# A one-step hybrid decoder trunk: decay projection in four column groups, and one ScalarE table for logarithm and exponential

## The chip, the cores and the metric

The kernel runs on one core of one Trainium2 chip, in fp32. The metric is device time of one execution in microseconds, the median of the runs shown.

## The reference, cut to what matters

One layer of a hybrid trunk over 288 tokens: 256 of one prompt and 32 of eight sample sequences (four each), width 2048.

```python
h = rms_norm(x, g_mix)
proj = h @ w_in          # columns: a_u, a_v, qkv, z, then a_dec (8) and b_beta (8)
# mixer A: u * (tril(W_s) v + b), v layer-normed per group
# mixer B, per head of 8:
q, k = l2_norm(q), l2_norm(k)              # x * rsqrt(sum(x*x) + EPS)
beta = sigmoid(b_beta)
g = -exp(a_log) * softplus(a_dec + dt_bias)
o, s = gated_delta_rule(q, k, v, g, beta, s0)
o = rms_norm(o, g_out) * silu(z)
x = x + concat(out_a, out_b) @ w_out
x = x + hier_moe(rms_norm(x, g_ffn))       # 4 groups x 8 experts, top 1 group, top 2 experts
x = x + (p @ w_ple) * sigmoid(rms_norm(x, g_ple) @ w_ple_gate)
y = rms_norm(x, g_final)
```

Every root is computed on ScalarE as a logarithm and an exponential: `exp(-0.5 * ln(s/n + eps))`.

## The kernel before, in words

The work is one program per engine, held together by semaphores; the order on each engine is written by hand.

**Prologue.** ScalarE squares x (`rms`, L1006) and takes the root, VectorE scales the rows, TensorE transposes them, and VectorE and ScalarE write `hT`, the normalised input with the 2048 features on partitions in 16 blocks of 288 tokens. The input projection is made in pieces of 128 columns (`Projection`, L583): a piece is 16 matmuls with the weights stationary (128x128) and `hT` moving (288 columns). Each fp32 matmul leaves two records in the trace. Piece order in a head is Q, K, V, VA, U, Z; four pieces (`AHEAD`) run before head 0. ScalarE copies each finished piece out of its PSUM bank (`piece_out`, L1035), with gelu for VA and U and silu for Z; two banks alternate.
Between pieces 1 and 2 stands the decay projection (L607 to L610): three token tiles times 16 blocks, 48 matmuls with `hT` stationary and the 16 columns of `wab` moving, into columns 0 to 48 of bank 2. VectorE copies the result to `ab` (L1342), adds the bias, and with ScalarE's exponentials and one logarithm (L1060 to L1064) makes the decay `g` and beta. TensorE waits for `g` behind piece 3 (L614), takes cumulative sums, and VectorE spreads the values by head (L1376). `wab` is loaded by ScalarE's DMA queue (L1023), one of nine small loads there.

**Heads.** Eight heads, seven in a loop and the last unrolled. TensorE's work of a head is a chain of small matmuls and transposes that waits for VectorE and ScalarE; between its links it runs matmuls of the next head's pieces (`FILL`, L85: how many behind each link; `LAST_FILL` for the last head, which has only what is left of two pieces). ScalarE in a head (L1071) does: copy `csT`; silu of the convolution; squares of q and k and of the layer-norm rows; then the **first root group** (L1100 to L1103): q/k roots on 2 x 288 columns (`rstd`, L996: logarithms, then exponentials), then the small layer-norm root; copy of piece U with gelu; exponentials of the decay (L1106 to L1108); copies; piece Z with silu; the copies of the inversion levels; at the end squares of the output and the **second root group** (L1149, L1150), and the copy of piece VA of the next head with gelu. A head opens on TensorE with the transposes of VA (L638), which wait for that copy.
Only VectorE's `qk` products (L1423, L1424) and the transposes behind them (L658) wait for the q/k roots.

**Behind the heads.** SyncE starts the output weights (L443) after the stores of the last head's states. TensorE makes the output projection (`dense`, L769): token tiles stationary, 512 columns moving; the 32 sample rows as 32-wide stationary tiles in four column groups of the array (L785 to L789). Then the transposes and the router, the root of the second norm (L1211 to L1215) which VectorE's routing waits for (L1574), and the experts: 16 pairs, their weights (in chunks of 1 MB) through a ring of 12 slots, each load released by TensorE's use of the slot. Last the embedding gate and the final norm.

ScalarE evaluates a function with a table set that has to be in place; a table load (ACT_TABLE_LOAD) stands in the instruction stream where the set changes. The kernel places one by hand (L1258); the others are placed when the program is built. Nearly all ScalarE functions are issued through the helper `f`, so their line is L987; TensorE's matmuls have L553 and many transposes L556.

Of the kernel before, what the change touches and what calls it, by code (L numbers as in the profile page):

```python
# [13 lines left out]
P = 128  # L14
D_MODEL = 2048
KT = D_MODEL // P
PROMPT = 256
SEQS, SEQ_LEN = 8, 4
SAMPLE = SEQS * SEQ_LEN
TOK = PROMPT + SAMPLE  # L20
TILES = ((0, 128), (128, 128), (256, SAMPLE))
HEADS = 8
WIDTH = 1024
# [30 lines left out]
def _constants():  # L54

    a = np.arange(P)
    row, col = a[:, None], a[None, :]
    same = (row // SEQ_LEN) == (col // SEQ_LEN)
    parts = [("ident", row == col), ("triu", row <= col), ("before", row < col), ("ones", row >= 0 * col),
             ("causal", row >= col), ("strict", row > col),  # L60
             ("low0", (row % 2 == 1) & (col == row - 1))]
    for lev in range(LEVELS):
        b = 1 << lev
        parts.append((f"mt{lev}", (col // b % 2 == 1) & (row // b == col // b - 1)))
    parts += [("iota", np.broadcast_to(np.arange(CAP)[None, :], (P, CAP))),
              ("iota99", np.broadcast_to(99 + np.arange(EXPERTS)[None, :], (P, EXPERTS))),
              ("rep", row == a[None, :SAMPLE] % SEQ_LEN),
              ("seq", row // SEQ_LEN == np.arange(SEQS)[None, :]),
              ("btriu", (same & (row <= col))[:, :SAMPLE]), ("ball", same[:, :SAMPLE]),
              ("bcausal", (same & (row >= col))[:, :SAMPLE]), ("bstrict", (same & (row > col))[:, :SAMPLE]),  # L70
              ("token", row + P * np.arange(3)[None, :] - NO_ROW),
              ("last_row", np.where(row == P - 1, TOK - 1.0, NO_ROW))]
    at = 0
    for name, m in parts:
        CONSTS[name] = (at, m.shape[1])
        at += m.shape[1]
    return np.concatenate([m.astype(np.float32) for _, m in parts], axis=1)
# [5 lines left out]
AHEAD = 4  # L83
# [30 lines left out]
def trunk(nc, d, o):  # L114

    ctx = ExitStack()
    with ctx:
        def sb(name, shape, dt=F32):
            return ctx.enter_context(nc.sbuf_tensor(name, shape, dt))
# [4 lines left out]
        def sems(*names):  # L124
            return {n: sem(n) for n in names}
# [6 lines left out]
        hT = sb("hT", [P, KT, TOK])  # L132
        mixT = sb("mixT", [P, KT, TOK])
        ring = sb("ring", [P, SLOTS * SLOT])
        ps = ctx.enter_context(nc.psum_tensor("ps", [P, 8, 512], F32))

        def C(name, rows=P, cols=None):
            at, n = CONSTS[name]
            return cst[0:rows, at:at + (cols or n)]
# [19 lines left out]
        grow = sb("grow", [3 * KT, P])  # L159
        gT = sb("gT", [P, 3, KT])  # L160
        gJ = sb("gJ", [P, KT])
        wab = sb("wab", [P, KT, 2 * HEADS])
        wr = sb("wr", [P, KT, GROUPS + EXPERTS])
        rbias = sb("rbias", [P, GROUPS + EXPERTS])
        goutT = sb("goutT", [P, 1])
# [13 lines left out]
        ab = sb("ab", [P, 3, 16])  # L179
# [66 lines left out]
        ot = w(TOK)  # L246
# [51 lines left out]
        ld = sems("ld_const", "ld_x0", "ld_x1", "ld_x2", "ld_small", "ld_route", "ld_conv")  # L298
# [2 lines left out]
        norm = sems("ss_zero", "rstd", "hnorm", "tile_T", "tile_out_v", "tile_out_a")  # L301


        dec = sems("prep_mm", "prep_v", "prep_a")

        E = sems("st_ld", "w_ld", "s0_ld", "st_T", "st_in", "vaT_T", "conv_r", "cs_r", "cs_T",
                 "cs_cp", "cs_st", "va_st", "s2_st", "sn_st", "qkv_r", "sq_r", "ss_mm", "qk_r", "tok_mm", "dd_r", "D_r",
# [15 lines left out]
        w_in = d["w_in"].rearrange("l (k p) n -> p (l k) n", p=P)  # L323
# [227 lines left out]
        def _(pe):  # L551
            def mm(out, lhsT, rhs, start=True, stop=True):
                return pe.matmul(out, lhsT, rhs, start=start, stop=stop)  # L553
# [49 lines left out]
            gemm = Projection([(s, 16, s - 1 if s >= 2 else None) for s in range(AHEAD)])  # L603
            gemm.go(2 * KT)

            pe.wait_ge(ld["ld_small"], 16 * 4)
            for t, (off, n) in enumerate(TILES):  # L607
                for k in range(KT):
                    last = mm(ps[0:n, 2, t * 16:(t + 1) * 16], hT[:, k, off:off + n], wab[:, k, :], k == 0, k == KT - 1)
            last.then_inc(dec["prep_mm"], 1)  # L610
            gemm.go((AHEAD - 2) * KT)


            pe.wait_ge(dec["prep_v"], 3)  # L614
            g = pre[:, 0]
# [202 lines left out]
            for k in range(KT // 2, KT + 1):  # L818
                last = routed(k)
            last.then_inc(R["lgT_mm"], 1)  # L820
            pe.wait_ge(R["lgT_r"], 1)
            for t, (off, n) in enumerate(TILES):
                last = tr(ps[0:n, 0, t * 36:(t + 1) * 36], lgT[:, off:off + n], GROUPS + EXPERTS)
# [129 lines left out]
            for t, (off, n) in enumerate(TILES):  # L953
                for k in range(2):
                    last = tr(ps[:, 5 + k, off:off + n], pin[0:n, t, k * P:(k + 1) * P], n)
# [29 lines left out]
        def _(act):  # L985
            def f(out, in_, func=ACT.Copy, **kw):
                return act.activation(out, in_, func, **kw)  # L987
# [32 lines left out]

            act.wait_ge(norm["ss_zero"], 1)
            rms(ready=lambda t: act.wait_ge(ld[f"ld_x{t}"], 16))
            act.dma_start(wab[:, :, :], w_in[:, :, 6 * WIDTH:6 * WIDTH + 2 * HEADS]).then_inc(ld["ld_small"], 16)  # L1023
            act.dma_start(alog[:, :], d["a_log"].to_broadcast([P, HEADS])).then_inc(ld["ld_small"], 16)
            act.dma_start(dtb[:, :], d["dt_bias"].to_broadcast([P, HEADS])).then_inc(ld["ld_small"], 16)
            act.dma_start(goutT[:, :], d["g_out"].rearrange("l (p a) -> p (l a)", a=1)).then_inc(ld["ld_small"], 16)
# [44 lines left out]
            def head(h, fill):  # L1071
# [18 lines left out]
                for s in range(3):  # L1090
                    last = f(qkvT[:, s, PROMPT:TOK].rearrange("p (b c) -> p b c", c=SEQ_LEN),
                             acc_s[:, s], ACT.Silu)
# [4 lines left out]
                for t, (_, n) in enumerate(TILES):  # L1097
                    last = f(lnj[0:n, t, :], vd[0:n, t, :], ACT.Square, accum_out=lnr[0:n, t:t + 1])
                ac(last)
                act.wait_ge(E["ss_mm"], h1)  # L1100
                rstd([(rn[:, 0, :], ps[:, 2, 0:TOK], P), (rn[:, 1, :], ps[:, 4, 0:TOK], P)], 1, E["rn_r"])
                ac.wait()
# [6 lines left out]
                for t, (_, n) in enumerate(TILES):  # L1109
# [3 lines left out]
                    last = f(vb[0:n, t, :], vt, scale=hs[0:n, t, 2:3])  # L1113
# [6 lines left out]
                for lev in range(1, LEVELS):  # L1120
                    v = snap(h * (LEVELS - 1) + lev)
                    act.wait_ge(lev_mm, v)
                    last = f(T1[:, :, :], ps[:, 5, 0:256].rearrange("p (t n) -> p t n", t=2))
                    if lev == 1:
                        last = f(T1s[0:SAMPLE, :], ps[0:SAMPLE, 5, 256:256 + SAMPLE])
# [20 lines left out]
                pieces_out()  # L1146
                act.wait_ge(E["os_r"], h1)
                f(osq, oS, ACT.Square).then_inc(E["osq_r"], 1)
                act.wait_ge(E["oss_mm"], h1)  # L1149
                rstd([(orn, ps[:, 3, 0:TOK], P)], P, E["or_r"])  # L1150
                pieces_out()
# [31 lines left out]
            for half in range(2):  # L1183
# [4 lines left out]
                if not half:  # L1188
# [3 lines left out]
                    for t in range(3):  # L1192
                        last = half_squares(t, 0, ss_a)
# [9 lines left out]
            for q in range(4):  # L1203
                tiles_out(1, KT // 2 + 2 * q, KT // 2 + 2 * q + 2, D_BANKS)
                if q < 3:
                    last = half_squares(q, 1024, ss)
# [4 lines left out]
            for t in range(3):  # L1211
                last = f(rs2[:, t:t + 1], ss[:, t:t + 1], ACT.Ln, scale=1.0 / D_MODEL, bias=ln_b[:, t:t + 1])
# [58 lines left out]
            for k in range(2):  # L1271
                last = f(pT[:, k, :], ps[:, 5 + k, 0:TOK])
# [25 lines left out]
        def _(v):  # L1298
            ch = Chain(v, vec_chain)
            ts, tt, st, cp = v.tensor_scalar, v.tensor_tensor, v.scalar_tensor_tensor, v.tensor_copy  # L1300
# [14 lines left out]
                    ts(hT[:, k, :], ps[:, banks[k % len(banks)], 0:TOK], gT[:, ph, k:k + 1], None, ALU.mult).then_inc(norm["tile_out_v"], 1)  # L1315


            v.memset(eps[:, :], EPS)
            v.memset(lnr[:, :], 1.0)
            v.memset(ss_a[:, :], 1.0)  # L1320
# [18 lines left out]

            v.wait_ge(ld["ld_small"], 16 * 4)  # L1340
            v.wait_ge(dec["prep_mm"], 2)
            cp(ab[:, 0:2, :], ps[:, 2, 0:32].rearrange("p (t c) -> p t c", t=2))  # L1342
            ch(cp(ab[0:SAMPLE, 2, :], ps[0:SAMPLE, 2, 32:48]))
            ch.wait()
            for t in range(3):
                last = tt(pre[:, 1, t, :], ab[:, t, 0:HEADS], dtb[:, :], ALU.add)
# [10 lines left out]
            for t in range(3):  # L1357
                last = st(out=pre[:, 0, t, :], in0=pre[:, 6, t, :], scalar=-1.0, in1=ngexp[:, :], op0=ALU.mult, op1=ALU.mult)
            last.then_inc(dec["prep_v"], 1)
            v.wait_ge(dec["prep_v"], 3)  # L1360
            v.wait_ge(dec["prep_mm"], 3)
            cp(pre[:, 5, 0:2, :], ps[:, 3, 0:16].rearrange("p (t c) -> p t c", t=2))
            cp(pre[0:SAMPLE, 5, 2, :], ps[0:SAMPLE, 3, 16:24])
            cp(pre[:, 6, 0:2, :], ps[:, 3, 24:40].rearrange("p (t c) -> p t c", t=2))
# [10 lines left out]
            for kind, src in enumerate((0, 5, 3, 4, 2)):  # L1375
                last = cp(sc[:, :, :, kind].rearrange("p h t -> p t h"), pre[:, src])  # L1376
# [415 lines left out]
```

## Time and profile before

| | before |
|---|---|
| median of 3 runs | 2035.06 us (2034.82 to 2043.15) |
| the profiled execution | 2031.98 us, span 2030.2 us |
| mean granted TensorE clock | 0.968 |
| busy: TensorE, its weight loads, VectorE, ScalarE | 1828.3, 947.9, 556.8, 430.3 us |
| ACT_TABLE_LOAD | 106, of 1283 ns each |
| chain that ended last: TensorE, DMA, VectorE, ScalarE | 69%, 19%, 4%, 4% |

TensorE is busy for nine tenths of the span. Stages by time: prologue to 91 us, heads to 668 us, output projection and routing to 861 us, experts to about 1836 us, the rest to the end. The granted clock is a fraction of full speed: 1.00 is 2.4 GHz, 0.50 is 1.2 GHz.

### The profile page before, as it was taken

What the parts mean: (1) busy time and instruction counts of PE and PEld (TensorE: products, weight loads), DVE (VectorE), ACT (ScalarE), POOL (GpSimd) and SP (SyncE); (2) the same over time, 40 slices, a digit from 0 to 9 for tenths busy, and PEclk for the clock granted to TensorE, in tenths of its full rate; (3) what the DMA queues carried; (4) which work ended last, traced back from release to release, by engine and by line L of the source; (5) the groups of instructions that cost most, each with busy time, mean ns of one, the idle gap of its engine ahead of it and who ended that gap; (6) DMA issues with size and microseconds to landing.
All of it is one profiled execution on the core that took longest, in us unless ns stands there. A gap on an engine that the chain in (4) does not pass through costs nothing.

```text
span 2030.2 us, 22643 instructions
## 1 busy us (share of the span) xinstructions
PE 1828.3 (90%) x8033; PEld 947.9 (47%) x8033; DVE 556.8 (27%) x1772; ACT 430.3 (21%) x921; POOL 21.2 (1%) x38
## 2 busy tenths in 40 slices
PE   5999999999997799599999889999889999889994
PEld 3787787777775333233333333333333333334331
DVE  1234334334434110312222212222212222202023
ACT  2235435425523110311010110010110010102013
POOL 0000000000000000000000000000000000000000
PEclk9899999999999899799999999999999999998997
DMA  9334434434410832289999999999999999994201
GB/s 217 85 88 117 111 76 127 110 87 106 121 36 2 315 136 104 88 324 422 421 421 422 422 421 421 422 422 422 422 421 422 421 419 420 421 410 177 83 21 47
DMA packets 198446, 515.19 MB, mean 254 GB/s; under 512 B 18408, under 2 KB 139104, under 8 KB 147296
## 3 DMA queue, kind: packets, MB, share of 16 engines
q1 hardware_dynamic: 188144, 509.10, 66.0%
q0 software_dynamic: 2304, 4.86, 0.6%
q10 hardware_dynamic: 7968, 0.83, 0.4%
q8 instruction: 19, 0.31, 0.1%
q14 instruction: 11, 0.09, 0.0%
HBM read 516.77 MB, written 9.90 MB: 259 GB/s over the span
## 4 chain that ended last, share of the span: by engine, by line
PE 69%; DMA 19%; DVE 4%; ACT 4%; issue 2%; ACTq 1%; SPq 0%; DVEq 0%; POOL 0%; POOLq 0%
PE ps L553 65%; DMA ring<-in_w_down_dram 18%; PE ps L556 3%; ACT L987 1%; ACT ring L987 1%; ACT hb L987 1%; DVE ring L1405 1%; PE ps L895 0%; DMA ring<-in_w_out_dram 0%; DVE ring L1760 0%; SPq L459 0%; DMA x<-in_x_prompt_dram 0%; ACTq L1030 0%; DVE x L1552 0%; ACTq L1031 0%
## 5 line engine op out<-in xcount | busy, mean ns | idle before, releaser
L553 PE MATMUL ps<-ring,hT 128*64 128x512 f32 (+2 forms) x2432 | 587.5, 598 | 35.5 <-DMA ring<-in_w_up_dram 34.9
L553 PE MATMUL ps<-ring,mixT 128*64 128x512 f32 (+2 forms) x1456 | 386.3, 601 | 56.2 <-DMA ring<-in_w_down_dram 32.3
L553 PE MATMUL ps<-hT,ring 128*128 128x288 f32 x1536 | 419.9, 421 | 0.6 <-issue 0.6
L553 PEld LDWEIGHTS ps<-ring,hT 128*64 128x64 f32 (+2 forms) x2432 | 196.5, 141 | 398.7 <-issue 396.0
L553 PEld LDWEIGHTS ps<-hT,ring 128*128 128x128 f32 x1536 | 288.5, 196 | 73.3 <-issue 0.7
L553 PEld LDWEIGHTS ps<-ring,mixT 128*64 128x64 f32 (+2 forms) x1456 | 135.7, 145 | 291.7 <-issue 288.1
L987 ACT ACT_TABLE_LOAD x106 | 136.0, 1283 | 75.9 <-PE ps L553 67.1
L553 PE MATMUL ps<-ring 128*128 128x128 f32 (+3 forms) x880 | 125.8, 275 | 6.0 <-DVE ring L1478 4.1
L553 PEld LDWEIGHTS ps<-ring 128*128 128x128 f32 (+3 forms) x880 | 115.9, 187 | 31.3 <-DVE ring L1478 10.5
L553 PE MATMUL ps<-mixT,wpT 128*128 128x512 f32 (+1 forms) x384 | 130.1, 601 | 0.0
L987 ACT ACTIVATE ring<-ps 128x256 f32<-128x256 f32 (+5 forms) x176 | 47.5, 310 | 254.6 <-PE ps L553 242.7
L987 ACT ACTIVATE hT<-ps 128x512 f32<-128x512 f32 x64 | 31.6, 494 | 310.2 <-PE ps L553 253.7
L1703 DVE TENSOR_TENSOR x<-x,ps 128x512 f32<-128x512 f32 x128 | 87.9, 687 | 24.9 <-PE ps L553 23.3
L1671 DVE TENSOR_SCALAR hT<-ps,gJ 128x128 f32<-128x128 f32 x128 | 35.9, 343 | 200.0 <-PE ps L556 200.0
L553 PEld LDWEIGHTS ps<-mixT,wpT 128*128 128x128 f32 (+1 forms) x384 | 49.8, 162 | 78.7 <-issue 53.6
L987 ACT ACTIVATE wpT<-ps 128x288 f32<-128x288 f32 x16 | 6.6, 410 | 313.2 <-PE ps L895 313.2
L1695 DVE COPY mixT<-ps 128x512 f32<-128x512 f32 x16 | 11.1, 692 | 222.8 <-PE ps L553 222.8
L987 ACT ACTIVATE mixT<-ps 128x512 f32<-128x512 f32 (+1 forms) x34 | 19.8, 586 | 233.8 <-PE ps L553 232.3
L1475 DVE TENSOR_TENSOR ring<-ring,ps 128x256 f32<-128x256 f32 x40 | 16.9, 422 | 116.5 <-PE ps L553 116.5
L987 ACT ACTIVATE hb<-ps 128x288 f32<-128x288 f32 (+3 forms) x56 | 25.3, 451 | 107.3 <-PE ps L553 81.4
L1707 DVE TENSOR_TENSOR x<-x,ps 32x512 f32<-32x512 f32 x64 | 43.6, 681 | 6.1 <-PE ps L553 5.4
L1687 DVE TENSOR_TENSOR mixT<-hT,ps 128x256 f32<-128x256 f32 x16 | 6.7, 421 | 140.0 <-ACT hT L987 140.0
(217 smaller groups left out, 1012.1 us busy)
## 6 DMA issues: line engine op xcount, KB each, us to landing
ring<-in_w_gate_dram SPq DMA_DIRECT2D x128, 1024.0 KB, 23.0
ring<-in_w_up_dram SPq DMA_DIRECT2D x128, 1024.0 KB, 25.0
ring<-in_w_down_dram SPq DMA_DIRECT2D x128, 1024.0 KB, 22.9
ring<-in_w_in_dram SPq DMA_DIRECT2D x48, 1024.0 KB, 5.9
ring<-in_w_out_dram SPq DMA_DIRECT2D x16, 1024.0 KB, 17.0
ring<-in_w_ple_gate_dram SPq DMA_DIRECT2D x16, 1024.0 KB, 18.4
hb<-in_state_delta_dram SPq DMA_DIRECT2D x8, 512.0 KB, 5.2
out_dram<-hb SPq DMA_DIRECT2D x8, 512.0 KB, 3.7
```

The source lines that it names most:

```text
L553: return pe.matmul(out, lhsT, rhs, start=start, stop=stop)
L556: return pe.transpose(out, in_, C("ident", n, n))
L987: return act.activation(out, in_, func, **kw)
L1405: last = st(out=acc[:, s, 0:RAW - PAD], in0=raw[:, s, j:j + RAW - PAD], scalar=hcw[:, j, s:s + 1], in1=acc[:, s, 0:RAW - PAD], op0=ALU.mul ...
L1475: tt(X[:, :, :], X[:, :, :], two(6), ALU.subtract)
L1671: last = ts(xT[:, k, :], ps[:, j, i * P:(i + 1) * P], gJ[:, k:k + 1], None, ALU.mult)
L1687: tt(hx[:, 0], sg[:, 0], up(6), ALU.mult).then_inc(M["h0"], 1)
L1695: cp(yx[:, 512:1024], ps[:, 1, :]).then_inc(M["y_v"], 1)
L1703: tt(xs, xs, ps[:, ((4, 5), (6, 7), (0, 1), (2, 3))[n][t], :], ALU.add).then_inc(M["add"], 1)
L1707: last = tt(xs, xs, ps[32 * n:32 * n + 32, 5, :], ALU.add)
```

## The change

It does two things.

- The decay projection swaps its operands: a block of `wab`, widened with zero columns to 32, is stationary and `hT` (288 columns) moves. Block k goes to column group k mod 4 of the array, so four partial sums of [32, 288] lie on 128 partitions of bank 2; 16 matmuls take the place of 48. VectorE copies them to `ot`, and behind piece 2 three matmuls with `ot` stationary and a constant of 16 columns (`sum4`, ones where row mod 32 is the column) add the four partial sums and turn them back to tokens on partitions, in columns 304 to 352 of the bank. VectorE fills `wab` with zeros first, ScalarE waits for that ahead of the load, and the load writes 16 of each 32 columns.
- Ahead of the first and of the second root group of each head stands an explicit load of a table set with both logarithm and exponential, `natural_log_exp_and_others`. The other roots and the logarithm of the prologue have none.

```diff
@@ -67,6 +67,7 @@
               ("rep", row == a[None, :SAMPLE] % SEQ_LEN),
               ("seq", row // SEQ_LEN == np.arange(SEQS)[None, :]),
               ("btriu", (same & (row <= col))[:, :SAMPLE]), ("ball", same[:, :SAMPLE]),
+              ("sum4", row % 32 == np.arange(2 * HEADS)[None, :]),
               ("bcausal", (same & (row >= col))[:, :SAMPLE]), ("bstrict", (same & (row > col))[:, :SAMPLE]),
               ("token", row + P * np.arange(3)[None, :] - NO_ROW),
               ("last_row", np.where(row == P - 1, TOK - 1.0, NO_ROW))]
@@ -159,7 +160,7 @@
         grow = sb("grow", [3 * KT, P])
         gT = sb("gT", [P, 3, KT])
         gJ = sb("gJ", [P, KT])
-        wab = sb("wab", [P, KT, 2 * HEADS])
+        wab = sb("wab", [P, KT, 32])
         wr = sb("wr", [P, KT, GROUPS + EXPERTS])
         rbias = sb("rbias", [P, GROUPS + EXPERTS])
         goutT = sb("goutT", [P, 1])
@@ -301,7 +302,7 @@
         norm = sems("ss_zero", "rstd", "hnorm", "tile_T", "tile_out_v", "tile_out_a")
 
 
-        dec = sems("prep_mm", "prep_v", "prep_a")
+        dec = sems("prep_mm", "prep_v", "prep_a", "abT_r", "wab_zero")
 
         E = sems("st_ld", "w_ld", "s0_ld", "st_T", "st_in", "vaT_T", "conv_r", "cs_r", "cs_T",
                  "cs_cp", "cs_st", "va_st", "s2_st", "sn_st", "qkv_r", "sq_r", "ss_mm", "qk_r", "tok_mm", "dd_r", "D_r",
@@ -604,11 +605,16 @@
             gemm.go(2 * KT)
 
             pe.wait_ge(ld["ld_small"], 16 * 4)
+            for k in range(KT):
+                g = 32 * (k % 4)
+                last = mm(ps[g:g + 32, 2, 0:TOK], wab[:, k, :], hT[:, k, :], k < 4, k >= KT - 4)
+            last.then_inc(dec["prep_mm"], 1)
+            gemm.go(KT)
+            pe.wait_ge(dec["abT_r"], 1)
             for t, (off, n) in enumerate(TILES):
-                for k in range(KT):
-                    last = mm(ps[0:n, 2, t * 16:(t + 1) * 16], hT[:, k, off:off + n], wab[:, k, :], k == 0, k == KT - 1)
+                last = mm(ps[0:n, 2, 304 + t * 16:304 + (t + 1) * 16], ot[:, off:off + n], C("sum4"))
             last.then_inc(dec["prep_mm"], 1)
-            gemm.go((AHEAD - 2) * KT)
+            gemm.go((AHEAD - 3) * KT)
 
 
             pe.wait_ge(dec["prep_v"], 3)
@@ -1020,7 +1026,8 @@
 
             act.wait_ge(norm["ss_zero"], 1)
             rms(ready=lambda t: act.wait_ge(ld[f"ld_x{t}"], 16))
-            act.dma_start(wab[:, :, :], w_in[:, :, 6 * WIDTH:6 * WIDTH + 2 * HEADS]).then_inc(ld["ld_small"], 16)
+            act.wait_ge(dec["wab_zero"], 1)
+            act.dma_start(wab[:, :, 0:2 * HEADS], w_in[:, :, 6 * WIDTH:6 * WIDTH + 2 * HEADS]).then_inc(ld["ld_small"], 16)
             act.dma_start(alog[:, :], d["a_log"].to_broadcast([P, HEADS])).then_inc(ld["ld_small"], 16)
             act.dma_start(dtb[:, :], d["dt_bias"].to_broadcast([P, HEADS])).then_inc(ld["ld_small"], 16)
             act.dma_start(goutT[:, :], d["g_out"].rearrange("l (p a) -> p (l a)", a=1)).then_inc(ld["ld_small"], 16)
@@ -1097,6 +1104,7 @@
                 for t, (_, n) in enumerate(TILES):
                     last = f(lnj[0:n, t, :], vd[0:n, t, :], ACT.Square, accum_out=lnr[0:n, t:t + 1])
                 ac(last)
+                act.preload_act_table_set("natural_log_exp_and_others")
                 act.wait_ge(E["ss_mm"], h1)
                 rstd([(rn[:, 0, :], ps[:, 2, 0:TOK], P), (rn[:, 1, :], ps[:, 4, 0:TOK], P)], 1, E["rn_r"])
                 ac.wait()
@@ -1146,6 +1154,7 @@
                 pieces_out()
                 act.wait_ge(E["os_r"], h1)
                 f(osq, oS, ACT.Square).then_inc(E["osq_r"], 1)
+                act.preload_act_table_set("natural_log_exp_and_others")
                 act.wait_ge(E["oss_mm"], h1)
                 rstd([(orn, ps[:, 3, 0:TOK], P)], P, E["or_r"])
                 pieces_out()
@@ -1315,6 +1324,7 @@
                     ts(hT[:, k, :], ps[:, banks[k % len(banks)], 0:TOK], gT[:, ph, k:k + 1], None, ALU.mult).then_inc(norm["tile_out_v"], 1)
 
 
+            v.memset(wab[:, :, :], 0.0).then_inc(dec["wab_zero"], 1)
             v.memset(eps[:, :], EPS)
             v.memset(lnr[:, :], 1.0)
             v.memset(ss_a[:, :], 1.0)
@@ -1339,8 +1349,10 @@
 
             v.wait_ge(ld["ld_small"], 16 * 4)
             v.wait_ge(dec["prep_mm"], 2)
-            cp(ab[:, 0:2, :], ps[:, 2, 0:32].rearrange("p (t c) -> p t c", t=2))
-            ch(cp(ab[0:SAMPLE, 2, :], ps[0:SAMPLE, 2, 32:48]))
+            cp(ot, ps[:, 2, 0:TOK]).then_inc(dec["abT_r"], 1)
+            v.wait_ge(dec["prep_mm"], 3)
+            cp(ab[:, 0:2, :], ps[:, 2, 304:336].rearrange("p (t c) -> p t c", t=2))
+            ch(cp(ab[0:SAMPLE, 2, :], ps[0:SAMPLE, 2, 336:352]))
             ch.wait()
             for t in range(3):
                 last = tt(pre[:, 1, t, :], ab[:, t, 0:HEADS], dtb[:, :], ALU.add)
@@ -1358,7 +1370,7 @@
                 last = st(out=pre[:, 0, t, :], in0=pre[:, 6, t, :], scalar=-1.0, in1=ngexp[:, :], op0=ALU.mult, op1=ALU.mult)
             last.then_inc(dec["prep_v"], 1)
             v.wait_ge(dec["prep_v"], 3)
-            v.wait_ge(dec["prep_mm"], 3)
+            v.wait_ge(dec["prep_mm"], 4)
             cp(pre[:, 5, 0:2, :], ps[:, 3, 0:16].rearrange("p (t c) -> p t c", t=2))
             cp(pre[0:SAMPLE, 5, 2, :], ps[0:SAMPLE, 3, 16:24])
             cp(pre[:, 6, 0:2, :], ps[:, 3, 24:40].rearrange("p (t c) -> p t c", t=2))
```

## Rows read from the trace of the kernel before

**Rows 1.** windows: us, busy PE, PEld, DVE, ACT, POOL (x), PEclk, DMA share, GB/s

```profile
860.00:1830.00 970.00, 885.70 (x3967) 340.03 (x3968) 236.63 (x580) 91.87 (x240) 19.12 (x32) 0.99 1.00 414
57.73:69.15 11.42, 11.42 (x97) 11.34 (x95) 0.00 (x0) 0.48 (x2) 0.00 (x0) 0.69 0.37 92
63.00:65.00 2.00, 2.00 (x11) 2.00 (x11) 0.00 (x0) 0.00 (x0) 0.00 (x0) 0.50 0.02 4
241.00:242.00 1.00, 1.00 (x4) 0.71 (x3) 0.96 (x3) 0.93 (x1) 0.00 (x0) 0.50 1.22 292
```

**Rows 2.** waits of TensorE, whole span: us in total, times, longest

```profile
PE ps L553 <- DMA ring<-in_w_out_dram: 10.3, 1, 10.3
...
PE ps L638 <- ACT hb L987: 8.6, 7, 1.2
...
PE ps L658 <- DVE ring L1424: 3.9, 4, 3.3
```

**Rows 3.** timeline, TensorE, prologue: start, us, line, operation, count

```profile
57.73 11.49 PE L553 MATMUL ps<-wab,hT 128*128 128x16 f32 x96
69.15 17.36 PE L553 MATMUL ps<-hT,ring 128*128 128x288 f32 x64
```

**Rows 4.** timeline, ScalarE, prologue: the copies of pieces 2 and 3

```profile
78.79 0.48 ACT L987 ACTIVATE ring<-ps 128x256 f32<-128x256 f32 x2 [6.57 <-PE ps L553]
...
86.55 0.41 ACT L987 ACTIVATE hb<-ps 128x288 f32<-128x288 f32 x1 [5.98 <-PE ps L553]
```

**Rows 5.** groups by form, TensorE, 677 to 860 us, the output projection

```profile
L553 PE MATMUL ps<-ring,mixT 128*128 128x512 f32 x256 | 118.9, 619 | 13.0 <-DMA ring<-in_w_out_dram 10.3 <-DVE x L1552 2.7
L553 PE MATMUL ps<-ring,mixT 128*32 128x512 f32 x128 | 17.1, 605 | 0.0
```

**Rows 6.** timeline, VectorE, prologue: first and last of the decay chain

```profile
69.33 0.19 DVE L1342 COPY ab<-ps 128x32 f32<-128x32 f32 x1 [30.98 <-PE ps L553]
...
72.77 0.24 DVE L1358 SCALAR_TENSOR_TENSOR pre<-pre,ngexp 128x8 f32<-128x8 f32 x3
```

**Rows 7.** timeline, ScalarE, head 1, first root group

```profile
175.75 0.89 ACT L987 ACTIVATE ring<-ps,eps 128x288 f32<-128x288 f32 x2
176.66 1.28 ACT L987 ACT_TABLE_LOAD   x1
177.95 0.78 ACT L987 ACTIVATE ring<-ring 128x288 f32<-128x288 f32 x2
```

**Rows 8.** timeline, ScalarE, end of head 0, second root group

```profile
157.07 1.28 ACT L987 ACT_TABLE_LOAD   x1
160.68 0.50 ACT L987 ACTIVATE ring<-ps,eps 128x288 f32<-128x288 f32 x1 [2.32 <-PE ps L553]
...
162.95 1.28 ACT L987 ACT_TABLE_LOAD   x1
164.24 0.41 ACT L987 ACTIVATE hb<-ps 128x288 f32<-128x288 f32 x1
```

**Rows 9.** timeline, TensorE, head boundaries (L638 opens a head)

```profile
160.48 3.07 PE L553 MATMUL ps<-hT,ring 128*128 128x288 f32 x12
164.78 0.54 PE L638 MATMUL ps<-cst,hb 128*128 128x128 f32 x3 [1.24 <-ACT hb L987]
...
237.88 0.54 PE L638 MATMUL ps<-cst,hb 128*128 128x128 f32 x3 [1.24 <-ACT hb L987]
...
312.03 0.55 PE L638 MATMUL ps<-cst,hb 128*128 128x128 f32 x3 [1.24 <-ACT hb L987]
```

**Rows 10.** timeline, SyncE's queue, end of the last head

```profile
668.57 44.39 SPq L443 DMA_DIRECT2D ring<-in_w_out_dram  x16
```

**Rows 11.** timelines, ScalarE and VectorE, routing

```profile
840.16 1.28 ACT L987 ACT_TABLE_LOAD   x1
...
842.14 1.28 ACT L987 ACT_TABLE_LOAD   x1
...
843.84 0.57 DVE L1574 SCALAR_TENSOR_TENSOR mixT<-ps,rs,rbias 128x36 f32<-128x36 f32 x3 [5.65 <-ACT rs L987]
```

## The prediction

> **What bounds the kernel now.** I read the stages first (busy time in windows), then what TensorE waited for over the whole span, then the timelines of TensorE, ScalarE and VectorE around the places that the diff touches, and last the chain of work that ended last. The experts take about 970 us and there the DMA engines are full at 414 GB/s [rows 1]: nothing in the diff touches that stage, and its loads are released by TensorE's progress, so it keeps its length and only moves as a block. Ahead of it TensorE sets the pace. Between 39 us and 664 us it has few waits, and they are the places where the change can give something back [rows 2]: seven waits at the head boundary (8.6 us in all, 1.23 each) for a ScalarE result, and four for the normalised keys, of which one (3.3 us, in the last head) is long and the other three are 0.2 each. The reader should see in rows 1 that the narrow decay projection (57.73 to 69.15) has a granted clock of 0.69: it starts at full speed and falls to 0.50, the lower level, while only 16 columns are moved per stationary load.
>
> **Part 1, the decay projection.** It takes 11.42 us of TensorE, with no gap, 96 records for 48 calls (each fp32 call leaves two) [rows 3]. The piece behind it still starts at the lower clock: it ends at 78.75 (ScalarE's copy of it starts at 78.79), 9.6 us after 69.15, while the next one, at full clock, takes 86.55 - 78.79 = 7.76 us [rows 3, 4]. That is 0.243 us for one of its 32 records of 288 columns.
> Added are 16 calls, 32 records, of 288 columns on 32-wide stationary tiles in four column groups. The nearest row is the sample part of the output projection, 32-wide as well and spread over four groups: 128 records of 512 columns in 17.1 us, 0.134 each, where a full-width record takes 118.9 / 256 = 0.464 [rows 5]. So four groups do run beside each other. Scaled by columns: 0.134 x 288 / 512 = 0.075, times 32 = 2.4 us. Bounds: a perfect quarter, 7.76 / 4 = 1.9 us; no overlap at all, 7.8 us. I take 2.4, since that row has the same tile and the same two records per group. Then three matmuls against the summing constant (6 records): at the average of the old narrow ones, 11.42 / 96 = 0.12, they cost 0.7. With no narrow stretch in front, both pieces should run at full clock.
> New stretch: 2.4 + 7.76 + 0.7 + 7.76 = 18.6 us. Old: from 57.73 to the end of the second piece at 69.15 + 17.36 = 86.51, 28.8. **Gain 10.2 us**, 1.8 of it from the clock.
> What is hidden: VectorE's copy of 288 columns (0.4, as ScalarE's copy of that size in rows 4) runs under piece 2 (7.76), and TensorE's new wait for it stands behind that piece; if the copy were late, piece 3 and the cumulative sums would queue behind the wait. The chain from the projection to the decay values goes from 69.33 to 73.01 [rows 6], 3.7 us, and would now start about 0.7 after piece 2, with all of piece 3 (7.76) over it: 4 us to spare. ScalarE copies piece 2 only behind its part of that chain, as now; the bank is wanted one piece later. The zero fill of the wider tile is one VectorE instruction at the very start, while ScalarE waits for x; ScalarE's new wait ahead of its queue of small loads is met by then. The weights arrive as before, in the same pieces; sixteen more constant columns are under 1% of that load. These cost 0. The stretch behind it (the sums, the two waits of VectorE and TensorE up to head 0) moves as it is.
>
> **Part 2, one table for logarithm and exponential.** A switch is a load of 1.28 us. In head 1 the logarithm ends at 176.64, the load starts at 176.66 and the exponential at 177.95 [rows 7], so a removed load gives 1.31, of which I leave 0.05 for the wait on the logarithm's own semaphore: 1.25. The explicit load takes the place of the one that already stands ahead of the first logarithm (157.07) [rows 8]: no cost. Per head three loads go at the first root group and one at the second.
> - Head boundary, heads 0 to 6. Second group [rows 8]: logarithm to 161.18, load, exponential, load for gelu at 162.95, copy of the next head's piece at 164.24, TensorE goes on at 164.78 [rows 9]. Without the load the gelu table is in at 162.95, but the piece's matmuls end only at 160.48 + 3.07 = 163.55 [rows 9], so the copy starts at 163.59. Gain 0.65, not 1.28: what is late next is TensorE itself. 7 x 0.65 = **4.5 us**.
> - First group, heads 0 to 6: three loads, 3.8 us of ScalarE, nearly all hidden by the fill matmuls. The three waits of 0.2 go [rows 2], and about 0.1 at the next transposes: **0.8 us**.
> - Last head: almost no fill, so the load between logarithm and exponential stands open. The wait of 3.3 [rows 2] shrinks by 1.25, and what follows is one chain: **1.25 us**. The two loads of the small root group are not followed by work that waits. At the end of that head the load is off the path: SyncE starts the output weights at 668.57 [rows 10], behind the state's store, and TensorE waits 10.3 us for them [rows 2].
> - Routing, not in the diff. The last head leaves the joint table in place and only copies and squares follow, which today force no load. So the loads at 840.16 and 842.14, with VectorE waiting for their result until 843.84 [rows 11], should both vanish: **2.5 us**.
> Here a page speaks. The rows give 1.31 us per switch, from the end of one function to the start of the next. The Trainium skill (ScalarE: Activation LUTs, section "What ACT_TABLE_LOAD costs") puts a drain of 1380 ns beside the load, 2.66 us per switch. By that figure the last head and the routing would give 7.8 instead of 3.75, and the time would be 2011.8. The trace does not agree: no such gap shows between two neighbouring functions.
>
> **Sum.** 10.2 + 4.5 + 0.8 + 1.25 + 2.5 = 19.25 us. The profiled execution took 2031.98 (span 2030.2) and would take 2012.7; it was 3.1 below the median of the three runs, 2035.06. Against the median: **2015.8**.
> **An uncertainty on both sides: the clock at the head boundary.** TensorE's boundary waits are sometimes followed by about 4 us at the lower level (0.50 from 241 to 242 in rows 1). Rows 9: a head without it takes 237.88 - 164.78 = 73.10, one with it 312.03 - 237.88 = 74.15. Heads 0, 2, 4 and 5 have it. With all timing shifted it can be none or all of eight, 4 x 1.05 us either way: 2011.6 to 2020.0.
>
> **Rivals.**
> - The four groups don't overlap for 288 columns (7.76 instead of 2.4, 5.4 less): 2021.2. Against it: rows 5. For it: both records of a call go to the same group, and accumulation over four rounds.
> - The boundary dips come in all heads: 2020.0. For it: the boundary keeps about half of its wait (0.6 of 1.23), and four of eight heads have the dip now.
> - The change does not do what it says: the loads placed ahead of each function come all the same, and the explicit one is added. Then every root group has one more. At the first group it stands open: 1.28 in the three heads that already wait and the last, some 0.75 in the other four, 8.1 us; at the second it ends at 157.07 + 2.57 = 159.64, before 160.68, and is hidden. Part 1 stays: 2035.06 - 10.2 + 8.1 = 2033.0. For it: today each logarithm and exponential has its own load.
> - Slower: the 32-wide stage, which fills a quarter of the array per record, counts for the clock like today's narrow one, and the lower level, now followed by denser work, does not end in the piece behind it. Each microsecond of work at half clock costs one more; it decides from 29 us of such work. Half of head 0 (36 us) gives 2052. Against it: today it is over within the piece behind the narrow stage [rows 3, 4], and the packed records of rows 5 run at full pace.
>
> **How the numbers follow.** Forecast 0.69, all dips 0.11, no overlap 0.10, loads still there 0.08, slower 0.02. Faster by over 0.5% (10.2 us, about what a measurement of this kernel can tell from no change) holds in the first three: 0.90; within it 0.08; slower 0.02. The forecast's own range is 2011.6 to 2020.0. Upwards it is taken to no overlap with two more dips (2021.2 + 2.1, 2023.3), downwards by 0.5 for perfect packing and 0.6 for the spread of the runs: 2010.5 to 2023.5.
>
> **What would show it.** The projection's records between 57.7 and about 60; piece copies by ScalarE some 8 us apart; granted clock 1.00 through both; head 0's first transposes near 78.6. Four fewer table loads per head (106 now, 106 - 8 x 4 - 2 = 72 after), none around the routing; boundary waits of 0.6; the long wait of the last head near 2.1. Wrong would be: packed records at 0.24 each, loads still between logarithm and exponential, or an experts' stage that changes its length.

## The result, and the profile after

| | before | after |
|---|---|---|
| median, 4 runs each | 2034.94 us (2033.33 to 2043.15) | 1991.74 us (1990.67 to 1993.86) |
| profiled execution, span | 2031.98, 2030.2 us | 1991.35, 1989.6 us |
| busy: TensorE, VectorE, ScalarE | 1828.3, 556.8, 430.3 us | 1814.1, 557.6, 386.4 us |
| ACT_TABLE_LOAD, without the one placed by hand that both have | 106 | 72 |
| mean granted TensorE clock | 0.968 | 0.971 |

The ratio is 0.9777, 95% interval 0.9757 to 0.9797: 43 us less, where 19 were forecast and 2010.5 was the lower end of the range. The prediction was wrong in size.

Where the 40.6 us of the two spans lie, by starting times of TensorE's groups in the two timelines:

| stretch | before | after | difference | forecast |
|---|---|---|---|---|
| start to first piece | 39.29 | 36.54 | -2.75 | 0 |
| pieces 0 and 1 | 18.44 | 17.14 | -1.30 | 0 |
| decay projection to cumulative sums | 28.62 | 18.41 | -10.21 | -10.2 |
| sums to head 0 | 2.43 | 2.43 | 0 | 0 |
| heads 0 to 6 | 517.50 | 504.65 | -12.85 | -5.3 |
| last head | 70.92 | 71.92 | +1.00 | -1.25 |
| output projection to experts | 188.32 | 185.81 | -2.51 | -2.5 |
| experts | 970.91 | 957.90 | -13.01 | 0 |
| behind the experts | 193.77 | 194.80 | +1.03 | 0 |

The projection and the routing came as worked out, and the stretch between them and head 0 kept its length as forecast. The rest did not: the experts and the start, which the change was not supposed to touch, the heads, the last head, and pieces 0 and 1. Pieces 0 and 1 take 17.0 to 18.7 us in the executions shown here, what stands behind the experts 193.7 to 195.2, and neither follows an edit. The timeline of TensorE in the changed kernel's prologue (start, us, line, operation, stationary and moving shape, count) answers to [rows 3]:

```profile
36.54 17.21 PE L554 MATMUL ps<-hT,ring 128*128 128x288 f32 x64 [0.64 <-issue]
53.68 2.15 PE L554 MATMUL ps<-hT,wab 128*32 128x288 f32 x32
55.76 8.03 PE L554 MATMUL ps<-hT,ring 128*128 128x288 f32 x32
63.62 0.68 PE L554 MATMUL ps<-cst,more 128*128 128x16 f32 x6
64.23 8.03 PE L554 MATMUL ps<-hT,ring 128*128 128x288 f32 x32
```

The packed projection takes 2.15 us (53.68 to about 55.8; 2.4 forecast) where the narrow one took 11.49. Each of the two pieces behind it takes the same 8.03; before, the first of them took 9.6 us, since it began at the half clock that the narrow stage had left. The same view at the head boundaries answers to [rows 9]:

```profile
145.42 3.07 PE L554 MATMUL ps<-hT,ring 128*128 128x288 f32 x12
149.06 0.54 PE L644 MATMUL ps<-cst,hb 128*128 128x128 f32 x3 [0.58 <-ACT hb L993]
...
220.76 0.55 PE L644 MATMUL ps<-cst,hb 128*128 128x128 f32 x3 [0.58 <-ACT hb L993]
...
292.46 0.55 PE L644 MATMUL ps<-cst,hb 128*128 128x128 f32 x3 [0.58 <-ACT hb L993]
```

The boundary wait is 0.58 instead of 1.24. And every head from head 1 on lasts 71.70 us: the alternation of 73.10 and 74.15 is gone. ScalarE's timeline at the end of head 0 answers to [rows 8]:

```profile
142.01 1.28 ACT L1157 ACT_TABLE_LOAD   x1
145.62 0.50 ACT L993 ACTIVATE ring<-ps,eps 128x288 f32<-128x288 f32 x1 [2.32 <-PE ps L554]
146.15 0.44 ACT L993 ACTIVATE ring<-ring 128x288 f32<-128x288 f32 x1
146.61 1.28 ACT L993 ACT_TABLE_LOAD   x1
148.52 0.41 ACT L993 ACTIVATE hb<-ps 128x288 f32<-128x288 f32 x1 [0.63 <-PE ps L554]
```

The explicit load (L1157) stands where the old one stood, the exponential follows the logarithm with 0.03 between them, and the copy waits 0.63 for TensorE's last matmuls: as in the forecast. In the routing, against [rows 11], the three lines below have no load between them any more:

```profile
813.65 0.40 ACT L993 ACTIVATE more<-ps 36x288 f32<-36x288 f32 x1 [0.77 <-PE ps L554]
813.96 0.65 ACT L993 ACTIVATE rs<-ss,ln_b 128x1 f32<-128x1 f32 x3
814.64 0.20 ACT L993 ACTIVATE rs<-rs 128x3 f32<-128x3 f32 x1
```

The experts are the surprise. The same 800 us in the windows view, before and after (us, busy of PE, PEld, DVE, ACT, POOL, granted clock, DMA share, GB/s):

```profile
900.00:1700.00 800.00, 733.65 (x3307) 282.01 (x3305) 199.44 (x490) 77.70 (x205) 15.43 (x26) 1.00 1.01 421
```

```profile
900.00:1700.00 800.00, 743.37 (x3346) 284.31 (x3342) 199.12 (x492) 75.94 (x198) 16.62 (x28) 1.00 1.01 427
```

The DMA engines are full in both, and the same bytes move at 427 instead of 421 GB/s. Over the 403 MB of expert weights (384 loads of 1 MB) that is the 13 us. A full queue that became faster is hardly a matter of order or waits; something in how the transfers are made had changed, and the diff issues the same ones.

### The profile page after: what moved, and what is told of

Same layout as the page of the kernel before. It is cut to its first block, busy times and chain, and to the rows that moved or that the text cites. A ratio compares the mean times of both kernels' runs of the same rounds, so it can differ in the third digit from the quotient of the medians.

```text
span 1989.6 us, 22495 instructions
## 1 busy us (share of the span) xinstructions
PE 1814.1 (91%) x7975; PEld 935.6 (47%) x7975; DVE 557.6 (28%) x1774; ACT 386.4 (19%) x887; POOL 21.2 (1%) x38
## 4 chain that ended last, share of the span: by engine, by line
PE 75%; DMA 18%; DVE 3%; ACT 1%; issue 1%; ACTq 1%; SPq 0%; DVEq 0%; POOL 0%; POOLq 0%
PE ps L554 71%; DMA ring<-in_w_down_dram 17%; PE ps L557 3%; ACT hb L993 1%; PE ps L901 0%; DMA ring<-in_w_out_dram 0%; DVE ring L1772 0%; SPq L460 0%; DMA x<-in_x_prompt_dram 0%; ACT ring L993 0%; DVE x L1564 0%; ACTq L1037 0%; DMA mixT<-h_rows,slot_row 0%; DVE ring L1417 0%; ACT L993 0%
## 5 line engine op out<-in xcount | busy, mean ns | idle before, releaser
L554 PE MATMUL ps<-hT,ring 128*128 128x288 f32 x1536 | 413.0, 416 | 0.6 <-issue 0.6
L554 PEld LDWEIGHTS ps<-hT,ring 128*128 128x128 f32 x1536 | 283.5, 192 | 70.1 <-issue 1.2
```

## The experiments

The memory map in the built program gave a theory. Buffers are laid out one behind the other, the constants first. Their 16 new columns are 64 bytes per partition, and they move x, `hb`, `hT`, `mixT`, the ring, `wab` and `wr` from an address 192 bytes past a multiple of 256 to a multiple of 256.

**Placement alone, the edits at the old placement, and each edit alone.** Each adds or removes lines as shown; "spare" is never used.

```diff
# e1_before_aligned: the kernel before, and
         cst = sb("cst", [P, N_CONST])
+        spare = sb("spare", [P, 16])
# e2_after_offset: the changed kernel, and the same line with [P, 48]
# e3_tables_only: the kernel before, and at both root groups of head()
+                act.preload_act_table_set("natural_log_exp_and_others")
# e4_projection_only: the changed kernel with [P, 48], without those two lines
```

> The kernel before, with one unused tile of 64 bytes per partition behind the constants: every buffer behind it moves by 64 bytes, from 192 bytes past a multiple of 256 to a multiple of 256 (as in the changed kernel), and nothing else changes. Theory A (placement): the 43 us are about 26 of the two edits and about 17 of the DMA engines, which write faster into buffers that start at a multiple of 256 bytes. Then the experts' stage (first transposes of the experts to the first of the embedding) falls from 971 to 958 us, the first piece starts near 36.5 instead of 39.3, and the time is 2035 - 17 = 2018. Theory B (the DRAM side, or the edits themselves, make the transfers faster): no change, 2035, experts 971.

> The changed kernel, with an unused tile of 192 bytes per partition behind the constants: buffers stand 192 bytes past a multiple of 256 again, as in the kernel before. Theory A: the gain of the placement goes, 1991.7 + 17 = 2009, experts 971, first piece near 39.3. What is left below 2035 is what the two edits themselves do, 26 us. Theory B: 1992, experts 958.

> The kernel before with the two explicit table loads alone; placement as before. By the steps of the prediction: 4.5 + 0.8 + 1.25 + 2.5 = 9 us, 2026. By the trace of the changed kernel (head period 71.70 in all heads instead of 73.10 and 74.15, routing 2.7 less, last head no gain): 7 heads 11 to 13, routing 2.7: 14 to 15 us, 2020. If the lower clock at the head boundary stays in some heads, 1.05 us more for each.

> The changed kernel without the two explicit table loads, and with the unused tile of 192 bytes, so that placement is as before. By the prediction: 10.2 us, 2025, all of it ahead of head 0. If the lower clock of the narrow stage also sets when the heads lose the clock, some of the dips at head boundaries go too (3 of 1.05 us). Both this and the tables alone should add to the gain of the two together at this placement (26).

| | median us | ratio to before, 95% | first piece | projection to sums | heads 0 to 6 | experts |
|---|---|---|---|---|---|---|
| before (10 runs beside them) | 2032.29 | | 39.29 | 28.62 | 517.50 | 970.91 |
| e1_before_aligned | 2020.49 | 0.9939 (0.9919 to 0.9959) | 36.24 | 30.26 | 518.01 | 957.94 |
| e2_after_offset | 2010.51 | 0.9885 (0.9861 to 0.9909) | 39.44 | 18.42 | 505.41 | 970.01 |
| e3_tables_only | 2019.56 | 0.9924 (0.9897 to 0.9951) | 39.35 | 28.61 | 505.27 | 970.25 |
| e4_projection_only | 2024.44 | 0.9959 (0.9941 to 0.9977) | 39.45 | 18.41 | 517.58 | 970.94 |

(The stretches are of the profiled executions.) The table decides it column by column. The experts' stage takes 958 when and only when the buffers start at a multiple of 256; it makes no difference which edits are in. The inputs in DRAM are the same in e1 as before, so it is the address in SBUF: theory B falls. The same holds for the first piece. The projection's column falls to 18.4 only with the projection; without it, it is 28.6 or 30.2 by the clock of the narrow stage (30.2 in e1, and in e5 and e6 below at the old placement). The heads' column moves only with the tables. The two edits alone save 12.7 and 7.9 us, together 20.6, and the two together 21.8: they add up within intervals of 4 to 6 us on each side. At the old placement the whole change would have been worth 21.8 us, near the 19.25 of the forecast.

The changed kernel is 18.8 us faster than e2 (1991.7 against 2010.5, measured at different times). Of the 19.2 us between the two profiled spans 12.1 lie in the experts and 2.9 at the start, the two stretches that placement moves by the table. The other 4.2 lie in stretches that differ between executions without a pattern by edit: 1.5 in pieces 0 and 1, 0.8 in head 0, 3.5 from the output projection to the experts, 0.4 behind the experts, and the last head is 2.0 longer. That these 4.2 come from placement is not shown.

e1 itself gains 11.8, not 17: the profile shows 13.0 in the experts and 3.05 at the start, and some of it given back where the granted clock was lower (its narrow stage takes 12.44 us at 0.63 instead of 11.49 at 0.69; output projection to experts 191.8 at 0.87 instead of 188.3 at 0.90).

The DMA view (line, queue, count, size, us from issue to landing, median) of the kernel before and of e1 shows it transfer by transfer. These lines are one of the three expert weights, the input weights, and the two largest loads of ScalarE's queue at the start:

```profile
ring<-in_w_up_dram SPq DMA_DIRECT2D x128, 1024.0 KB, 25.0
...
ring<-in_w_in_dram SPq DMA_DIRECT2D x48, 1024.0 KB, 5.9
...
wr<-in_w_router_dram ACTq DMA_DIRECT2D x1, 256.0 KB, 15.4
...
wab<-in_w_in_dram ACTq DMA_DIRECT2D x1, 128.0 KB, 9.0
```

```profile
ring<-in_w_up_dram SPq DMA_DIRECT2D x128, 1024.0 KB, 24.4
...
ring<-in_w_in_dram SPq DMA_DIRECT2D x48, 1024.0 KB, 5.5
...
wr<-in_w_router_dram ACTq DMA_DIRECT2D x1, 256.0 KB, 11.8
...
wab<-in_w_in_dram ACTq DMA_DIRECT2D x1, 128.0 KB, 5.4
```

The start gains more in rate than the experts do. From 12.5 to 18 us the queues are full, mostly with the first input weights, which land in rows of 512 bytes (128 columns of fp32) where the expert weights land in rows of 8 KB. The windows view of that stretch, of the kernel before and of e1 (last figure GB/s):

```profile
12.50:18.00 5.50, 0.69 (x2) 0.36 (x2) 1.95 (x4) 3.73 (x6) 0.00 (x0) 1.00 1.21 290
```

```profile
12.50:18.00 5.50, 0.69 (x2) 0.36 (x2) 1.87 (x4) 3.81 (x6) 0.00 (x0) 1.00 1.16 340
```

**How much alignment, and of which buffer.**

```diff
# e7_before_128: the kernel before, and
         cst = sb("cst", [P, N_CONST])
+        spare = sb("spare", [P, 48])
# e8_before_ring_aligned: the kernel before, and
+        spare = sb("spare", [P, 16])
         ring = sb("ring", [P, SLOTS * SLOT])
```

> The kernel before with an unused tile of 192 bytes behind the constants: buffers stand 128 bytes past a multiple of 256. If only a multiple of 256 is fast, experts 970 and 2032 as at 192 past; if 128 bytes are enough, experts 958 and 2020 as in e1_before_aligned.

> The kernel before with the unused tile of 64 bytes between mixT and the ring: the ring, wab and wr start at a multiple of 256, x, hb and hT stay 192 past one. The experts' weights go to the ring, so their stage should be 958. The first piece tells which buffer sets the prologue: 36.3 if it is wr and wab (the loads that block ScalarE's queue), 39.3 if it is x.

e7: 2036.43 against 2035.63 (ratio 1.0005, 0.9985 to 1.0025), experts 970.71. 128 past a multiple of 256 is as slow as 192 past. e8, one run: 2018.34, experts 958.48, first piece 36.82, 347 GB/s from 12.5 to 18 us. So it is not x, `hb`, `hT` or `mixT`: what counts is the ring, where the expert weights and the input weights land (the small buffers behind it moved with it). For the load of `wab` its own address is not enough: in e8 it starts at a multiple of 256 too and lands in 8.3 us, not 5.4; the load of `wr` lands in 12.0.

An offset of 64 was not tried, nor the source side. And in every fast kernel here the ring has one and the same address: 64 bytes before it, 128 behind it and 192 behind it are slow, but no second multiple of 256 was run.

The Trainium skill has a rule that fits (DMA: Bandwidth & Descriptors, section "How a descriptor splits into AXI transactions"): a transaction starts at a 256-byte boundary, so a descriptor of whole 256-byte pieces that does not begin on one needs one transaction more. As an estimate by that page, a row of 8 KB takes 33 instead of 32, 3%. The runs agree in the sign, and in that 128 past is no better than 192 past; the size here is 970.91 / 957.90, 1.4%, and the page speaks of reads, while here the destination was moved. That transactions are the reason is not shown.

**Which root group takes the clock dips away.**

```diff
# e5_first_root: the kernel before, and
+                act.preload_act_table_set("natural_log_exp_and_others")
                 act.wait_ge(E["ss_mm"], h1)
# e6_second_root: the kernel before, and
+                act.preload_act_table_set("natural_log_exp_and_others")
                 act.wait_ge(E["oss_mm"], h1)
```

> The kernel before with the explicit table load ahead of the first root group alone. It takes away TensorE's waits at the normalised keys and at the next transposes (0.73 us a head), not the one at the head boundary (1.24). Theory C (the clock at the head boundary falls when TensorE's boundary wait of 1.24 us comes on top of the other idle time, so the second root decides): dips stay in about half of the heads, fast heads 72.37, slow ones 73.4, last head about 1 less. Theory D (any shortening of the head moves the phase and the dips go by luck): no pattern of fast and slow heads can be told ahead.

> The kernel before with the explicit table load ahead of the second root group alone: the boundary wait falls from 1.24 to 0.58 and the waits inside the head stay. Theory C: no dips from head 1 on, all heads 72.43 long, so about 3.15 us more than 7 x 0.67 = 4.7; routing 2.7 less as well, since the last head leaves the joint table in place: 10 us in all, 2022. Theory D: some heads still have a dip of 1.05.

| | median us | ratio, 95% | periods of heads 1 to 6 |
|---|---|---|---|
| before (24 runs beside them) | 2035.63 | | 73.1, 74.15, 73.1, 73.99, 74.15, 73.01 |
| e5_first_root | 2027.67 | 0.9951 (0.993 to 0.9972) | 72.36, 72.36, 74.04, 72.36, 74.05, 72.28 |
| e6_second_root | 2026.50 | 0.9944 (0.9923 to 0.9966) | 72.43, 72.43, 72.43, 72.44, 72.43, 72.36 |

The first group takes 0.73 from a fast head and leaves dips; the second takes 0.66 from a fast head, 1.72 from a slow one, and leaves none. TensorE's timeline of the two kernels at a boundary:

```profile
383.84 0.55 PE L638 MATMUL ps<-cst,hb 128*128 128x128 f32 x3 [1.24 <-ACT hb L987]
...
385.39 0.51 PE L556 MATMUL ps<-cst,ring 128*27 128x128 f32 x3 [0.71 <-DVE ring L1400]
```

```profile
237.51 0.54 PE L638 MATMUL ps<-cst,hb 128*128 128x128 f32 x3 [0.58 <-ACT hb L987]
...
239.05 0.51 PE L556 MATMUL ps<-cst,ring 128*27 128x128 f32 x3 [0.71 <-DVE ring L1400]
```

What differs is the wait ahead of the head's first transposes, 1.24 against 0.58; the 0.71 behind them is the same. With 1.24 the granted clock falls to 0.50 behind some boundaries (two of the heads 1 to 6 in e5, three before, one of them at 241 us in [rows 1]), with 0.58 behind none of the heads 1 to 6, in eight profiled executions (after and its repetition, e2, e3, e6, e9, e10 and e11). Theory C stands: that the dips went was no luck of phase. e1, e4, e7 and e8, which keep the 1.24, keep three dips each, whatever else moved. Which boundaries dip among those with 1.24 stays open. A slow head of e5 is 1.69 longer than a fast one, where 1.05 was expected: before, a slow head had no wait at the keys that the edit could take away. Head 0 is longer in all of them (74.5 to 76.4); there TensorE works only 1.37 of the 4 us from 74 in the changed kernel, and the clock is 0.70 in the 4 us behind them.

**One column group instead of four.**

```diff
# e11_one_group: the changed kernel, and
-                g = 32 * (k % 4)
-                last = mm(ps[g:g + 32, 2, 0:TOK], wab[:, k, :], hT[:, k, :], k < 4, k >= KT - 4)
+                last = mm(ps[0:32, 2, 0:TOK], wab[:, k, :], hT[:, k, :], k == 0, k == KT - 1)
...
-                last = mm(..., ot[:, off:off + n], C("sum4"))
+                last = mm(..., ot[0:32, off:off + n], C("sum4", 32))
...
-            cp(ot, ps[:, 2, 0:TOK]).then_inc(dec["abT_r"], 1)
+            cp(ot[0:32, :], ps[0:32, 2, 0:TOK]).then_inc(dec["abT_r"], 1)
```

> The changed kernel with all 16 blocks of the projection in one column group instead of four (the sum then goes over 32 rows). It measures the group overlap by itself: 32 records of 288 columns one behind the other at 0.243 are 7.8 us instead of 2.15, 5.6 us more, and with the swap of operands alone the stage is still 3.6 us shorter than the narrow one at 11.4. If the clock falls for a stationary tile of 32 columns, the record at half clock takes 0.48 and the stage 15 us.

```profile
55.50 7.95 PE L554 MATMUL ps<-hT,wab 128*32 128x288 f32 x32
63.38 8.03 PE L554 MATMUL ps<-hT,ring 128*128 128x288 f32 x32
```

7.95 us for the same 32 records, 2.15 in four groups: 3.7 times. The granted clock stays 1.00 from 53 to 62, also with one group; the old narrow stage fell to 0.50. The swap of operands alone gives 3.5 of the 9.3 us of that stage, the groups the rest. Its one run took 1998.41.

**Beyond the change: the start.** In the changed kernel ScalarE's queue of small loads still holds up its first copies (DMA issues of ScalarE's queue, start and us):

```profile
20.41 4.57 ACTq L1037 DMA_DIRECT2D wr<-in_w_router_dram  x1
25.01 3.65 ACTq L1038 DMA_DIRECT2D rbias<-in_b_group_dram  x1
...
29.26 2.06 ACT L993 ACTIVATE hT<-ps,gT 128x288 f32<-128x288 f32 x5 [12.93 <-issue]
```

Two of them take 4.57 and 3.65 us to be issued, and only the router and the routing need these. So:

```diff
# e12_after_again: the changed kernel as it is
# e9_prologue_table: the changed kernel, and
+            act.preload_act_table_set("natural_log_exp_and_others")
             act.wait_ge(norm["ss_zero"], 1)
# e10_prologue_table_late_loads: e9, and the loads of gJ, wr and rbias behind
             act.wait_ge(dec["prep_v"], 1)
             tiles_out(0)
```

> The changed kernel once more, unchanged, beside the others of this call: about 1992, experts 958, heads 71.70 from head 1 on. It is what the next three are read against.

> The changed kernel with a third explicit load of the joint table, ahead of the first squares in the prologue: the two loads ahead of the root's logarithm and exponential (13.22 and 14.83 us) go. The normalised rows and TensorE's first transposes come 2.6 earlier. ScalarE is then blocked by its queue of small loads all the same (until 29), so only what the transposes gain ahead of that is left: theory E (the queue sets the first piece): 0 to 1.3 us; theory F (the root sets it): 2.6 us.

> As e9, and the five small loads that only the routing needs are issued behind ScalarE's copies of the first transposes instead of ahead of them. Theory E: ScalarE is free from about 18 instead of 29, TensorE's 48 transposes run through, and the first piece starts 2.6 + 1.8 = 4.4 us earlier, near 32.1; 1987 to 1988. Theory F: no more than e9.

| | median us (range) | ratio to before, 95% | first piece | projection | output projection to experts |
|---|---|---|---|---|---|
| e12_after_again | 1990.52 (1987.79 to 1993.09) | 0.9778 (0.9752 to 0.9803) | 36.60 | 53.88 | 185.82 |
| e9_prologue_table | 1990.16 (1985.47 to 1991.41) | 0.9768 (0.9741 to 0.9794) | 35.05 | 53.67 | 186.61 |
| e10_..._late_loads | 1987.35 (1986.37 to 1987.71) | 0.9757 (0.9735 to 0.9779) | 32.63 | 49.94 | 189.75 |

e9 starts the first piece 1.55 earlier and the projection only 0.2: the two pieces between take 18.62 instead of 17.28, as in the kernel before. The 1.55 is a little more than theory E's 1.3 and well under theory F's 2.6; e10 decides for E, with 32.63 where E said 32.1 and F no earlier than e9. In e10 the 48 transposes run through without a break:

```profile
18.20 13.80 PE L557 MATMUL ps<-cst,hb 128*128 128x128 f32 x48 [4.26 <-DVE hb L1320]
32.63 17.37 PE L554 MATMUL ps<-hT,ring 128*128 128x288 f32 x64 [0.64 <-issue]
49.94 2.15 PE L554 MATMUL ps<-hT,wab 128*32 128x288 f32 x32
```

The projection starts 3.9 us earlier, head 0 as well (70.78 against 74.72), and the output projection stage gives 3.9 back, for a reason that I did not follow up. The medians differ by 3.2 us in favour of e10 and its runs lie below all of e12's, but the intervals of the ratios overlap: probably the fastest version here, not surely.

## Why the prediction was wrong, point by point

- **The step that failed: "sixteen more constant columns are under 1% of that load. These cost 0", and with it that the experts' stage "keeps its length and only moves as a block".** I counted the bytes of the columns and not where they push everything behind them. e1 shows the placement alone: experts 957.94 against 970.91, first piece 3.05 earlier, 2020.49 against 2032.29. No term and no rival of the forecast had it, though its last line names a change of the experts' length as a sign of being wrong. Placement took the result outside the range: the two edits at the old placement measure 2010.51 beside 2032.29 for the kernel before, which is inside it, if only just, because the heads were under-sized too.
- **The clock at the head boundary.** I took the dips as luck of phase, none to all of eight, with four as the forecast. e6 shows a cause: they come with the boundary wait of 1.24 and not with 0.58. The term of 4.5 us for the boundary should have been 4.6 plus 1.06 for each of the three slow heads, 7.8 (e6 has 7.5 less in heads 0 to 6).
- **First root group.** 0.8 us forecast for seven heads. The fast heads alone gain 0.73 each (e5); I had read only the waits as the view of waits gives them (0.2), and not the distances between starts: in head 1 the transposes of the keys start 14.86 us behind the head's opening before and 14.51 in e5, and the next transposes 8.91 and 8.59 behind those. In slow heads it is 0.1. Once the dips are gone all seven heads can gain it, 5.1 us; with the 7.8 above that is the 12.85 measured.
- **Decay projection.** 10.2 forecast, 10.21 measured in that stretch (the medians of e4 and before differ by 7.9), for the reasons given: overlap of four groups (e11), no fall of the clock, the dependent chain hidden. The rival without overlap is excluded.
- **Loads that don't go away.** The rival is excluded: 72 loads, as counted.
- **Last head.** 1.25 forecast. The waits behave as argued (3.3 down to 0.5 at the keys, but 1.2 up to 2.9 at the squares ahead of it, since TensorE had been faster), yet the head is 1.0 longer. Up to the keys it is 1.28 us shorter, near the 1.25 forecast, and in the work behind them 1.56 more; then it loses 1.2 and 3.25, where the granted clock is lower, and gets 0.6 back at the wait for the output weights. Before, the same work (634.4 to 638.4, 659.4 to 663.4 and 663.4 to 667.4 us) had 1.00, 0.57 and 0.86. Windows of the changed kernel (stretch, us, busy of TensorE with its records, granted clock, DMA share, GB/s):

```profile
606.00:610.00 4.00, 3.06 (x12) 0.57 0.00 0
631.00:635.00 4.00, 4.00 (x14) 0.50 0.00 0
635.00:639.00 4.00, 4.00 (x7) 0.50 0.05 16
```

  The same stretch lasted 66.8 to 71.9 us in the kernels run here, and output projection to experts 185.8 to 192.1, without a pattern by edit. That spread is larger than the term of 1.25, so no stage time here confirms or refutes the term. What sets these is open.
- **Routing.** 2.5 forecast; TensorE's wait for the routing went from 10.2 to 7.5, for the reason given: the table that the last head leaves. That the whole stage shows 2.51 less is partly luck: e3 has the same shorter wait, and its stage lasts 189.5 against 188.3 before.
- **The page on table loads** (the Trainium skill, ScalarE: Activation LUTs, "What ACT_TABLE_LOAD costs": a drain of 1380 ns besides). The runs go by the rows: two loads less in the routing gave 2.7 us, not 5.3.
- **The rival that ends slower** did not happen: the clock is 1.00 through the packed stage and both pieces.

## What to carry to other kernels

When a change makes any tile longer, look at where every buffer behind it starts before arguing about anything else: here 64 bytes were worth about as much as the larger of the two edits (11.8 us, against 12.7 and 7.9). In a kernel with a full DMA queue, try a start of the landing buffers at a multiple of 256 bytes, by a spare tile if need be. And a wait of TensorE at a stage boundary costs more than its length when the clock falls behind it: shortening 1.24 us to 0.58 gave 0.66, and 1.72 where a dip had followed.

## What I had not expected of the hardware

- Transfers into SBUF at 0, 128 and 192 bytes past a multiple of 256: the same stage takes 957.9, 970.7 and 970.9 us, 427 against 421 GB/s. The first input weights, in rows of 512 bytes, gain more: 340 against 290 GB/s from 12.5 to 18 us.
- Four column groups of 32 overlap 3.7 times on fp32 records of 288 columns (7.95 to 2.15 us).
- Behind TensorE's idle time of 1.24 plus 0.71 us at a boundary the granted clock fell in some heads, behind 0.58 plus 0.71 in none of 48 (heads 1 to 6 of eight profiled executions).
